# Seventeen multiplications of a tile of ones ahead of the first projection

**Profiler page.** One profiled execution on the slowest core, in us unless ns is written; L12 is line 12 of the kernel. 1 busy time (PEld: TensorE's weight loads), 2 busy tenths in 40 slices (PEclk: granted clock), 3 DMA queues, 4 the chain that ended last, 5 costly groups with the idle time before them and its releaser, 6 DMA issues.

```text
span 565.4 us, 7096 instructions; the slowest of 8 cores (555.6 to 565.4 us)
## 1 busy us (share of the span) xinstructions
PE 535.0 (95%) x2716; PEld 448.2 (79%) x2716; DVE 382.6 (68%) x508; ACT 320.0 (57%) x416; POOL 0.2 (0%) x4
## 2 busy tenths in 40 slices
PE   1999899999999999999999999999999799999995
PEld 1998566997987897786688888888888677888884
DVE  3897573183575786667777956515327769998995
ACT  4967364352445446447778555444226667867772
POOL 0000000000000000000000000000000000000000
PEclk9999999999999999998999999999999989999999
DMA  7999809014002302349655474484229999999971
GB/s 222 330 339 327 290 5 338 27 39 148 8 30 76 112 1 112 111 127 320 252 174 199 152 240 167 149 287 155 80 80 299 327 349 320 317 347 336 311 290 38
DMA packets 30530, 110.71 MB, mean 196 GB/s; under 512 B 3520, under 2 KB 3904, under 8 KB 30368
## 3 DMA queue, kind: packets, MB, share of 16 engines
q1 hardware_dynamic: 30352, 110.05, 59.2%
q10 hardware_dynamic: 144, 0.20, 0.1%
HBM read 109.71 MB, written 0.52 MB: 195 GB/s over the span
## 4 chain that ended last, share of the span: by engine, by line
PE 83%; DMA 6%; DVE 5%; ACT 3%; issue 1%; SPq 0%; DVEq 0%; ACTq 0%
PE psum L682 23%; PE psum L683 22%; PE psum L684 22%; DMA w_raw<-in_w 4%; PE psum L814 3%; PE psum L813 3%; PE psum L916 3%; PE psum L722 2%; DMA xt_raw<-in_xt 2%; DVE w_lo L670 2%; PE psum L706 2%; PE psum L820 1%; PE psum L838 1%; ACT w_hi L1053 1%; PE psum L834 0%
## 5 line engine op out<-in xcount | busy, mean ns | idle before, releaser
L670 DVE TENSOR_TENSOR w_lo<-w_raw,w_hi 128x1024 fp32r<-128x1024 f32 x170 | 199.2, 1218 | 48.4 <-ACT w_hi L1053 48.0
L1053 ACT ACTIVATE w_hi<-w_raw 128x1024 fp32r<-128x1024 f32 x170 | 174.7, 1057 | 76.5 <-DMA w_raw<-in_w 45.2
L682 PE MATMUL psum<-xt_hi,w_hi 128*128 128x348 f32 x192 | 64.3, 335 | 12.3 <-DVE xt_lo L1334 12.3
L683 PE MATMUL psum<-xt_lo,w_hi 128*128 128x348 f32 x192 | 63.2, 329 | 0.0
L684 PE MATMUL psum<-xt_hi,w_lo 128*128 128x348 f32 x192 | 63.1, 329 | 0.0
L682 PEld LDWEIGHTS psum<-xt_hi,w_hi 128*128 128x128 f32 x192 | 37.3, 194 | 13.7 <-issue 12.4
L1118 ACT ACTIVATE z<-z,few 128x1044 f32<-128x1044 f32 x16 | 18.7, 1168 | 33.7 <-DVE few L1413 30.1
L682 PE MATMUL psum<-w_hi,xo_hi 128*128 128x512 f32 x84 | 35.6, 423 | 2.2 <-DVE w_lo L670 2.2
L683 PEld LDWEIGHTS psum<-xt_lo,w_hi 128*128 128x128 f32 x192 | 37.4, 195 | 0.0
L684 PEld LDWEIGHTS psum<-xt_hi,w_lo 128*128 128x128 f32 x192 | 37.3, 194 | 0.0
L1408 DVE CUSTOM_DVE_ANT_0 z<-psum,bias 128x1044 f32<-128x1044 f32 x16 | 19.9, 1245 | 22.4 <-PE psum L814 22.2
(11 more groups left out here) (214 smaller groups left out, 1080.0 us busy)
## 6 DMA issues: line engine op xcount, KB each, us to landing
w_raw<-in_w SPq DMA_DIRECT2D x184, 512.0 KB, 12.8
xt_raw<-in_xt SPq DMA_DIRECT2D x8, 522.0 KB, 12.4
x_raw<-in_w SPq DMA_DIRECT2D x8, 512.0 KB, 6.4
decay<-in_decay SPq DMA_DIRECT2D x1, 1504.0 KB, 9.8
bias<-in_dist SPq DMA_DIRECT2D x1, 522.0 KB, 3.3
xo_raw<-in_xo SPq DMA_DIRECT2D x1, 512.0 KB, 17.2
xq<-in_x_own SPq DMA_DIRECT2D x1, 512.0 KB, 17.7
x_res<-in_x_own SPq DMA_DIRECT2D x1, 512.0 KB, 18.9
```

Of the source, the lines that this page charges most:

```text
L670: return engine.tensor_tensor(lo[:, :], raw[:, 0:lo.shape[-1]], hi[:, :].bitcast(F32), ALU.subtract)
L682: nc.tensor.matmul(out, st_hi, mv_hi, start=first, stop=False)
L683: nc.tensor.matmul(out, st_hi, mv_lo, start=False, stop=False)
L1053: return nc.scalar.activation(dst, src, func, scale=scale)
```

**Timings so far.**

| what | value |
|---|---|
| time, median of 3 runs | 576.83 us (573.69 to 576.94) |
| span of the profiled execution, slowest core (3) | 565.4 us |
| spans of all cores | 555.6 to 565.4 us |
| TensorE busy, multiplications | 535.0 us, 95% |
| TensorE's share of the chain that ended last | 83% |
| VectorE, ScalarE busy | 68%, 57% |
| DMA, share of 16 engines | 59.5%, 110.71 MB |
| mean granted TensorE clock, core 3 and core 4 | 0.986 and 0.999 |

**Reference program.**

```python
h = jnp.concatenate([meta, x], axis=1)
u = rmsnorm(h, norm_mix_g[layer])
proj = u @ w_in[layer]
qa, ka, va, qr, kr, vr, gr_out, g_a, g_r = jnp.split(proj, SPLIT_POINTS, axis=-1)
...
y_da = diff_attention(qa, ka, va, lam, lam_init, da_head_g[layer])
y_ret = head_rms(retention(qr, kr, vr)).reshape(B, L, RET_WIDTH) * jax.nn.silu(gr_out)
merged = (jax.nn.sigmoid(g_a) * (y_da @ w_proj_da[layer])
          + jax.nn.sigmoid(g_r) * (y_ret @ w_proj_ret[layer]))
h = h + merged @ w_out[layer]
u = rmsnorm(h, norm_mlp_g[layer])
h = h + jnp.square(jax.nn.relu(u @ w_up[layer])) @ w_down[layer]
out = rmsnorm(h, final_norm_g)
```

**Change tried.** Ahead of its plan of steps TensorE multiplies the 128x128 float32 tile `ones` with itself, into the first 128 columns of a PSUM bank that the first steps don't use and that is overwritten later. Six multiplications wait for the tile of ones, six for the first weight tile to be in, five for the first token tile to be in. Nobody reads the results.

```diff
                 return last_rows((4, 5), mT_hi, mT_lo, *step)
 
+            def warm_up(n):
+
+                for _ in range(n):
+                    nc.tensor.matmul(psum[:, OWN_BANKS[1], 0:P], ones[:, :], ones[:, :], start=True, stop=True)
+
+            pe.wait_ge(S["ones"], 2)
+            warm_up(6)
+            pe.wait_ge(raw_in[sem_of[STREAM[0]]], 16)
+            warm_up(6)
+            pe.wait_ge(S["xt_in0"], 16)
+            warm_up(5)
             for step in PLAN:
                 run(step).then_inc(S["pe_step"], 1)
```

**Forecast.** The prediction took TensorE to bound the stage where the change acts; late cores save 1.6 to 2.1 us, part is given back, about 1.2 us stays: 576.83 - 1.2 = 575.6 us, range 573.0 to 577.8.

**After the run.** About level: a run takes 0.47% less time than it did.

Over 22 executions each, taken in turn, the kernel before took 575.62 us (median) and the changed one 573.62 us. The ratio is 0.9953, 95% interval 0.9932 to 0.9975: 0.25 to 0.68% faster, 2.7 us at the ratio's middle. On a second chip it was 0.9941 (0.9919 to 0.9962).

A forecast was written before the change was run, and what follows sets the result against it.

The forecast's parts named there:

- the 17 multiplications bring the clock up ahead of 15.2 us: Before TensorE's gapless work from 15.21 us: higher clock level comes early, shrinking 4.8 us to 2.65 us, 2.15 us saved.
- the real work starts up to 0.6 us later: At TensorE's first real multiplications: eleven added ones end near 12.1 us, 0.6 us late, absorbed by a 0.81 us pause.
- the late cores save 1.6 to 2.1 us, as TensorE bounds the stage of the first keys: From 15.21 to 20.02 us on TensorE: late cores gain 1.6 to 2.1 us, early ones next to nothing.
- some of the gain is given back at a transfer near 430 us: At core 3's transfer of 19.13 us at 429.67 us: an earlier core waits longer, leaving about 1.2 us of gain.
- The sum: Whole kernel: about 1.2 us kept, 576.83 - 1.2 = 575.6 us; within 1% given 0.93.

**Why the prediction was right in its range and wrong in its reason.**

The measured time lies in the forecast range, but by luck: the term that the forecast is made of gave nothing, and a cause that it doesn't name gave the gain.

**That the 17 multiplications bring the clock up ahead of 15.2 us: mostly right.** In the two traces of the change without the clock of 0.81, all 16 cores had reached the higher level by 15.0 us, but two fell back to the lower one, from 15.6 to 19.0 and from 14.8 to 18.2 us. The Trainium skill, "TensorE: Matmul & The Clock Gate", section on what is actually happening, says that the slow clock is the default and that activity lifts it; the traces agree: all cores of the kernel before start their first multiplications of 348 columns 0.29 us apart and later ones 0.16 us apart.

**That the real work starts up to 0.6 us later: oversized.** The first six took 2.93 us, 0.49 us each as counted, the other eleven 3.0 to 5.1 us on all but one of 24 cores and not 5.5. The first multiplication of real work followed its operands by 0.15 to 0.64 us, as against 0.15 us before.

**That the late cores save 1.6 to 2.1 us, as TensorE bounds the stage of the first keys: this is the step that failed.** It was read from core 3, one of two cores of eight that had no wait at the end of the first keys, where the projection of the retention's queries begins. The other six of the same trace waited there 0.88 to 1.72 us for VectorE to work out the rest of the first weight tile of the queries (what rounding leaves of it), and VectorE is busy on every core without a break from 20 to 34 us. An earlier TensorE only waits longer: on core 3 with the change run again, 1.72 us. Counted from the first tokens' rest, the queries started after 23.9 to 24.2 us in the kernel before and after 24.2 us in the changed one. Of the 1.57 us by which core 4 was ahead of core 3, some 0.6 us came from tokens that were in earlier and about 1.0 us from core 3's late clock; so the late clock cost about 1.0 us on the two cores without the wait and not 2.15, and next to nothing on the others. On two of 16 cores of the changed kernel a longer wait, 2.37 and 3.27 us, was followed by a clock of 0.50 near 35 us, and their queries were done at 49.0 and 49.9 us, while those of the others were done by 47.6. With 32 idle multiplications put into the stage, so that TensorE did bound it, the two cores with the latest clock started the queries some 2 us behind the rest. With the seventeen put ahead of that kernel too, the time was still no shorter, 1.0069 of the kernel before against 1.0062.

**That some of the gain is given back at a transfer near 430 us: did not matter.** TensorE's waits behind it add up to 2.24 us on the mean of eight cores before and to 2.19 us with the change on the same chip.

**The sum: 1.2 us forecast, 2.7 us measured on the first chip.** The forecast gain was 0.21% and the measured one 0.47%, and the forecast one was made of a term that is about zero on the mean.

The main cause of the measured gain is a shift of TensorE's instructions. The seventeen multiplications are 68 instructions more, and TensorE's program is fetched in packets of 16 KB on a queue of its own, which the profile counts on the core's 16 DMA engines beside the weights. Before, one block was fetched at 242.6 us on core 4, 0.9 us after a 512 KB weight tile was issued, and on the mean of eight cores the tile was in after 4.47 us; with the change the block is fetched 6 us earlier and the tile is in after 3.40 us. That 1.1 us went through ScalarE and VectorE to TensorE, which near 250 us began a step 0.7 us late on the mean and up to 2.0 us, and on 8 of 22 cores the granted clock then fell to 0.50 for some microseconds. Those cores ended 4.7 us later than the rest, and the time is that of the slowest of eight. That stretch alone took 1.35 us longer on the mean of the cores. With the same 68 instructions ahead of the kernel before, but next to no work and no early clock, the tile was in after 3.44 us, no core's clock fell there, and the undisturbed cores (14 of them) ended at 558.2 us, as with the change (558.7) and not as before (560.3). With the early clock kept and 188 further instructions, one whole block in all, the tile took 4.75 us, four of eight clocks fell, and the kernel took 1.0024 of the time before (0.9977 to 1.0072).

What stays open: how much of the 4.7 us is the drop itself. The cores that drop at 254 us often drop near 67 or 450 us as well, where both kernels have waits. That the fetched block and the tile's late part met on one DMA engine is read from the tail of 27 GB/s and the times; the records don't name the engine. A tile can also be late without a fetch, as one core of the kernel before with 32 idle multiplications shows (4.64 us). And near 67 us, where both kernels have the same two waits of 0.87 and 0.78 us, the clock fell on 6 of the 22 undisturbed cores before and on 1 of the 16 with the change; whether that is chance isn't shown, and it may be a small part of the gain.

**What to carry to other kernels.**

Before crediting an earlier start, look in all cores' traces at the next place where another engine's work ends the wait; one core without that wait proves little, and the slowest core is not the typical one. When a change adds or removes instructions of a long unrolled program, compare where its instruction blocks are fetched, since a weight tile that just makes it can lose 1 us to one of them; a version with the same number of instructions and no effect is the fair control. Where eight cores share one time, a wait that only now and then costs a drop of the clock can cost more than its mean: here 1.35 us on the mean of the cores and 2.7 us in the time.

**What the runs showed of the hardware that was not expected.**

- A fetch of 16 KB of instructions, 0.9 to 1.8 us long beside this tile, went with a last sixteenth of the 512 KB tile that was about 1 us late when it began within 3 us behind the tile's issue: first to last part 1.57 us against 0.51 us on core 4. Begun 0.6 us ahead of the issue (one core) or some 5 us ahead, it did no such harm.
- A wait of TensorE as short as 0.43 us, ahead of 250.41 us on core 2 of the kernel before on the second chip and the only one there from 240 to 252 us, was followed by a granted clock of 0.50 from 253.3 to 263.5 us. Other cores had waits of up to 1.12 us in the same step and kept 1.00, and without the full wait none of 24 cores fell there (two traces of the change, one of the kernel with 68 small instructions more).
- The same kernel on the same chip ran with some cores at 0.81 for some 160 us and others at 1.00: spans of 554.6 and 578.2 us in one execution.
